# Loads for later stages begun in the first feed-forward instead of the opening, and identity matmuls in pauses of TensorE

**Profile.** The page is one execution under the profiler, slowest core; times in us unless marked ns, Lnnn a source line. Parts: engine busy times, 40 slices in busy tenths (PEclk is TensorE's granted clock), DMA queues, the critical chain, the costliest instruction groups (busy, mean ns, idle before and its releaser), DMA issues. The chain is left out here.

```text
span 2182.7 us, 37144 instructions
## 1 busy us (share of the span) xinstructions
PE 2103.3 (96%) x15744; PEld 1874.4 (86%) x15744; DVE 1617.4 (74%) x2326; ACT 972.5 (45%) x1345; POOL 2.3 (0%) x8
## 2 busy tenths in 40 slices
PE   7999999999999999999999799989999999999998
PEld 5899999887899999977999689889799986768886
DVE  3887877777787788775887778676787776667556
ACT  3434534427543454344434466344454454215443
POOL 0000000000000000000000000000000000000000
PEclk9999999999999999999999999999999999999999
DMA  9866688430689768733988211300388822305541
GB/s 394 331 240 248 235 313 337 155 116 1 248 350 360 298 274 323 309 134 145 366 327 307 67 59 59 136 23 3 126 333 349 339 98 78 116 31 210 209 177 39
DMA packets 65812, 450.83 MB, mean 207 GB/s; under 512 B 7959, under 2 KB 9240, under 8 KB 12696
## 3 DMA queue, kind: packets, MB, share of 16 engines
q1 hardware_dynamic: 65688, 449.11, 53.4%
HBM read 448.03 MB, written 1.05 MB: 206 GB/s over the span
## 5 line engine op out<-in xcount | busy, mean ns | idle before, releaser
L541 PEld LDWEIGHTS banks<-ffn_h_split,ffn_weights_split 128*128 128x128 f32 x6336 | 769.6, 192 | 13.4 <-DVE ffn_weights_split L632 4.7
L541 PE MATMUL banks<-ffn_h_split,ffn_weights_split 128*128 128x256 f32 x6336 | 773.6, 284 | 7.3 <-DVE ffn_h_split L653 6.0
L826 DVE TENSOR_TENSOR ffn_weights_split<-weight_ring,ffn_weights_split 128x2048 fp32r<-128x2048 f32 x223 | 510.4, 2289 | 222.2 <-ACT ffn_weights_split L715 222.2
L715 ACT CAST ffn_weights_split<-weight_ring 128x2048 fp32r<-128x2048 f32 x223 | 424.0, 1901 | 162.7 <-PE banks L559 153.1
L559 PE MATMUL banks<-ffn_weights_split,ffn_hidden_split 128*128 128x512 f32 x1512 | 356.8, 392 | 2.4 <-DVE ffn_hidden_split L752 2.4
L559 PEld LDWEIGHTS banks<-ffn_weights_split,ffn_hidden_split 128*128 128x128 f32 x1512 | 280.9, 189 | 59.2 <-DVE ffn_hidden_split L752 2.8
L782 DVE CUSTOM_DVE_ANT_0 weight_ring<-weight_ring,first_arena,cols 128x1024 f32<-128x1024 f32 x196 | 240.5, 1280 | 0.4 <-ACT first_arena L725 0.4
L679 ACT ACTIVATE ffn_arena<-banks 128x256 f32<-128x256 f32 x132 | 50.6, 383 | 417.3 <-PE banks L541 417.3
L514 PE MATMUL banks<-ffn_h_split,ffn_weights_split 128*128 128x512 f32 x352 | 124.7, 399 | 0.2 <-DVE ffn_h_split L653 0.2
L516 PE MATMUL banks<-ffn_h_split,ffn_weights_split 128*128 128x256 f32 x352 | 98.7, 280 | 0.0
L121 ACT CAST weight_ring_split<-weight_ring 128x2048 fp32r<-128x2048 f32 x34 | 64.5, 1905 | 56.1 <-DMA weight_ring<-in_weights 38.4
(11 more groups left out here) (414 smaller groups left out, 2632.2 us busy)
## 6 DMA issues: line engine op xcount, KB each, us to landing
weight_ring<-in_weights SPq DMA_DIRECT2D x407, 1024.0 KB, 5.0
first_arena<-in_norm_rows SPq DMA_DIRECT2D x12, 512.0 KB, 7.2
first_arena<-in_c_rows SPq DMA_DIRECT2D x4, 512.0 KB, 11.9
first_arena<-in_ctx_rows SPq DMA_DIRECT2D x2, 1024.0 KB
h<-in_ctx SPq DMA_DIRECT2D x1, 1024.0 KB, 17.2
side<-in_x SPq DMA_DIRECT2D x1, 1024.0 KB
x<-in_x_rows SPq DMA_DIRECT2D x1, 1024.0 KB
hyena_tables<-in_hy_filt SPq DMA_DIRECT2D x1, 1024.0 KB
```

Source lines behind the costliest of these rows:

```text
L541: last = nc.tensor.matmul(bank[:, half * T:half * T + T], w[:, x, sl], hs[:, k, y, :], start=(k == 0 and x + y == 0), stop=(k == DT - 1 an ...
L715: nc.scalar.copy(wsplit[:, c % S, 0, :], raw).then_inc(self.split_hi.sem, 1)
L826: nc.vector.tensor_tensor(wsplit[:, c % S, 1, :], core.wbuf[:, (self.first + at(c)) % NSLOT, :], wsplit[:, c % S, 0, :].bitcast(F32), ALU. ...
```

**Old kernel.**

- median of three runs: 2187.61 us (2186.68 to 2189.37)
- the profiled execution: time: 2184.68 us
- the profiled execution: span, first to last instruction: 2182.7 us
- TensorE busy: 2103.3 us (96%), 15744 matmul records
- VectorE busy: 1617.4 us (74%)
- ScalarE busy: 972.5 us (45%)
- DMA: 450.83 MB, mean 207 GB/s
- TensorE's mean granted clock: 0.993 of 2.4 GHz

**Reference program.**

```
block 1, layer 0: feed-forward (context, then latent), attention, feed-forward
block 1, layer 1: feed-forward, Fourier mix, feed-forward
block 2, layer 0: recurrent mixer (gated delta rule and gated linear attention), SwiGLU
block 2, layer 1: Hyena mixer (long convolutions), SwiGLU, final RMS norm
```

**Change tried.** Two things. First, `later` in the opening keeps only x by features. The rows of ctx, the rows of x and the six tables become `ahead` of the context's feed-forward, so SyncE issues them behind the chunks up to place `at(20)`; VectorE waits for all eight ahead of the tail's coefficients. They use the same semaphore as before. Second, the tail with a `context` runs 68 identity matmuls into bank 0 behind the context's transposes, once VectorE's first step has read bank 0, and ahead of the wait for `done`. A tail without `nxt` and with `turn_at` other than 0 ends with 14 identity matmuls into bank 3; there are four such tails, at the ends of the blocks ahead of the attention, the Fourier, the recurrent and the Hyena mixers. The 16 identity matmuls behind t = 0 stay.

```diff
@@ -266,6 +266,8 @@
             return
         if self.context is not None:
             self.context.pe_turn(pe)
+            pe.wait_ge(self.steps.sem, self.steps.base + 1)
+            self.pe_warm(core.ps[0][:, 0:P], 68)
             pe.wait_ge(self.context.done.sem, self.context.done.base + DT)
         if self.turn_at == 0:
             pe.wait_ge(self.unit_dve.sem, self.unit_dve.base + 1)
@@ -287,6 +289,8 @@
                 self.pe_warm(core.ps[7][:, T + P:2 * T], 4 if nxt is not None else 16)
         if nxt is not None:
             self.pe_warm(core.ps[3][:, 0:P], 8)
+        elif self.turn_at:
+            self.pe_warm(core.ps[3][:, 0:P], 14)
 
     def pe_warm(self, place, n):
 
@@ -457,7 +461,7 @@
 
 
     def __init__(self, core, h, f, tail, sides=None, refresh=None, modulate=None, vector=None, before=None,
-                 opening=None, split_next=False, ahead=(), wide=False):
+                 opening=None, split_next=False, ahead=(), needs_ahead=False, wide=False):
         self.wide, self.opening, self.split_next, self.ahead = wide, opening, split_next, ahead
         self.core, self.h, self.f, self.tail, self.sides, self.refresh = core, h, f, tail, sides, refresh
         self.modulate, self.vector, self.before = modulate, vector, before
@@ -470,6 +474,8 @@
         self.silu_ready, self.gated = take("ffn_silu_ready", FFT), take("ffn_gated", FFT)
         self.hid_hi, self.hid_ready = take("ffn_hidden_hi", FFT), take("ffn_hidden_ready", FFT)
         self.copied, self.summed = take("attn_exp", FFT if wide else 0), take("attn_p_ready", FFT if wide else 0)
+        self.ahead_loaded = take("inputs_loaded_ahead", 16 * len(ahead) if needs_ahead else 0)
+        self.needs_ahead = needs_ahead
         self.modulated = take("ffn_modulated", DT + 1 if modulate else 0)
         self.vector_loaded, self.vector_ready = take("vector_loaded", 16 if vector else 0), take("vector_ready", 2 if opening else 1 if vector else 0)
 
@@ -843,6 +849,8 @@
             add(FFT - 1)
         gate(FFT - 1), hidden_lo(FFT - 1)
         dve.wait_ge(used.sem, self.first + slots.total())
+        if self.needs_ahead:
+            dve.wait_ge(self.ahead_loaded.sem, self.ahead_loaded.base + 16 * len(self.ahead))
         tail.dve_coefficients(dve)
         if nxt is not None:
             if not nxt.tail.late:
@@ -3219,11 +3227,12 @@
                 opening = Opening(core, cpad, (core.col("c"), core.col("c_ctx")), core.col("mod_b0"), mods[0], partial, hf, scale_1,
                                   [(crow[(0, 0)], broadcast(0, "c_rows")), (crow[(0, 1)], broadcast(1, "c_rows"))],
                                   [(cols[:, :], a["cols"]), (selector[:, :], a["selector"]), (consts[:, :, :], a["consts"])],
-                                  (hf[:, :, :], a["ctx"]), [(xm, a["x"]), (cx, a["ctx_rows"]), (x[:, :, :], a["x_rows"])] + tables)
+                                  (hf[:, :, :], a["ctx"]), [(xm, a["x"])])
                 tail = Tail(core, "ln", cx, vec(0, 2, 1), 0.5 / ALPHA, tail_space(spread, mix),
                             modulation=(vec(0, 4, 1), vec(0, 3, 1)), affine=ln(0, 0), out=hc, late=True, spread=0, turn_at=0)
                 ctx_ffn = FeedForward(core, hf, f, tail, sides_of(0, crow), modulate=(xm, hf, vec(0, 1), vec(0, 0)),
-                                      opening=opening)
+                                      opening=opening, needs_ahead=True,
+                                      ahead=[(cx, a["ctx_rows"]), (x[:, :, :], a["x_rows"])] + tables)
                 tail = Tail(core, "ln", x, vec(0, 2), 0.5 / ALPHA, tail_space(spread, mix, rows),
                             modulation=(vec(0, 4), vec(0, 3)), affine=ln(0, 0), out=hf, rows=ln_rows(0, 0), late=True, spread=1)
                 run(core, opening, ctx_ffn, FeedForward(core, hf, f, tail, sides_of(1, crow), before=ctx_ffn))
```

**Forecast.** The prediction took TensorE, busy nearly throughout, with its pauses and slow-clock stretches, as the bound. Its terms -4.1 + 3.7 + 6.4 - 3.0 = +3.0 us, added to 2187.6, gave 2190.6 us, range 2185.0 to 2195.0.

**Outcome.** The edit hardly moved the run time (+0.28%).

The changed kernel takes 2194.17 us in the median of 20 runs (2189.57 to 2201.3), the kernel before 2188.76 us in 20 runs beside them (2185.23 to 2192.56). The ratio is 1.0028, with a 95% interval of 1.0021 to 1.0035: slower by 6.1 us (4.6 to 7.7), a little more than the 0.2% that the prediction took for no change. (The two medians themselves lie 5.4 us apart.) The profiled execution took 2193.31 us.

What follows compares the result with a forecast made beforehand.

Steps and rivals of the forecast that it cites:

- The opening: First feed-forward: with the transfers moved, weight 14 comes earlier and TensorE begins chunks 5 and 6 at 68.3 us, -4.1 us.
- Where the loads go: Moved loads issue after weight 35; six buffers cover the delay of weight 36, so cost zero, at most 6.5 us.
- The 68: Tail of the fifth feed-forward: 68 identity matmuls last 15.2 us, outlast the 8.8 us wait and delay the second transposes, +3.7 us.
- The 14, cost: At four stage ends TensorE becomes last at the barrier, so each next stage starts 1.6 us later, +6.4 us.
- rival C: The barrier doesn't wait for the 14 matmuls: +0 instead of +6.4, so -3.4 us, 2184.2 us; chance 0.10.
- The 14, return: Full clock at the Fourier start (1.7 us) and the Hyena start (1.3 us), none at the other two places: -3.0 us.
- Rival A: Fourier and Hyena starts: low clock comes from the stages' own work, so no 3.0 us return; +6.0, 2193.6 us; chance 0.18.
- Rival B: Opening: the stall passes to a later transfer or VectorE's chain sets the pace; +6.1 us or more, about 2194; chance 0.12.
- E: First feed-forward: the moved loads starve it, +6 us on top; chance 0.03.
- D: Faster by over 0.2%: C, and the recurrent stage's low clock vanishes through the shift; -6.8 us, 2180.8 us; chance 0.07.

Runs made afterwards that it cites:

- 14: The kernel before with only the four groups of 14 identity matmuls added, against the kernel before: ratio 1.0024 (1.0014 to 1.0033).
- the change again: The changed kernel run once more, unchanged, with a second trace, against the kernel before: ratio 1.0022 (1.0011 to 1.0032).
- the run with the loads and 36: The kernel before with the moved loads and 36 identity matmuls in place of 68, no groups of 14: ratio 0.9979 (0.9969 to 0.9989).

**Why the prediction was right or wrong.**

The forecast was 2190.6 us, "the same, a little towards slower", with a range of 2185.0 to 2195.0. Measured were 2194.17 us: inside the range, in the direction of the lean, but +6.1 us and not +3.0. The excess of 3.1 us takes it over the 0.2% bound. Of it, the opening's term accounts for 1.3 to 1.5, the return of the 14 for 0.7 (by the traces) to about 2 (by the timed runs); the other terms were off by 0.3 each, in opposite directions. Point by point:

- **The opening, -4.1.** The mechanism held: the issue at 42.0, no wait of the cast, 24 matmuls in one piece, chunks 5 and 6 at 68.3. The size was read from one trace that held the low clock of 68 to 72 us. Counted from TensorE's first feed-forward matmul it was 3.8 us in such an execution and 2.3 without it, and of six traces without the moved loads four were without. So the mean is near 2.8, and the run with the loads alone measured 2.6. So the term was mis-sized by 1.3 to 1.5.
- **Where the loads go, 0.** Right: no wait for a DMA from 100 to 200 us.
- **The 68, +3.7.** Right in mechanism: two records each, 15.35 us, transposes waiting for TensorE itself. The lag of the second transposes was 17.8 us in the trace I used, and 17.4 in the mean of the six traces with nothing in that pause (16.5 to 17.9, as the low clock there lasts more or less long), against 21.4 with the 68: +4.0. The 68 begin at 1220.37 us and not near 1218: the +2.4 of the attention stands ahead of them.
- **The 14, cost +6.4.** Each group delays its stage by 1.52 to 1.55 us (from the last transposes to the first matmul 2.93 became 4.46 ahead of the attention, 3.92 became 5.47 ahead of Hyena): 6.1 in all. The barrier does wait for the matmuls; rival C falls.
- **The 14, return -3.0.** Here the reading failed, though the number came out near: "after the pause of 1.9 us ahead of 968.77 the clock is 0.72 [...] At the other two places no loss follows the pause." I took what one trace showed for what every execution does. In the six traces without matmuls at the ends, the clock falls behind the 1.9 us pause in 6 cases of 18 (attention three, Fourier two, recurrent one), and at Hyena, whose pause is 2.9 us, in 6 of 6. With 7, 14 or 28 matmuls it falls at none of 28 starts. A fall is worth 1.7 us at the attention and the Fourier stage. At Hyena it is worth less: the first 144 matmuls took 18.51 us in the mean of the six traces with it and 17.57 in that of the seven without, 0.9, where I had put 1.3. At the recurrent start it cost nothing that the trace shows: in the run with the loads alone the first 32 records took 8.83 us in place of 7.15, but the next matmuls need `in_w_gate` from the DMA, for which all the other traces wait 0.9 to 2.5 us there, and this one doesn't wait at all: they begin 8.8 us behind the start of the stage, in the other traces 8.1 to 9.6. That makes a mean return of 5/6 x 1.7 + 0.9 = 2.3 us by these counts; the timed runs say about 1 (+5.2 with the 14 alone, 5.0 within the change, against a cost of 6.1), with some 2 us of uncertainty either way. That 3.0 lies so near to 2.3 is luck: the attention's falls, which I didn't count, stand in for those of the Fourier stage, which I counted in every execution.
- **The sum with means:** -2.8 + 4.0 + 6.1 - 2.3 = +5.0 by the traces, inside the measured 4.6 to 7.7.
- **Rival A** ("the pauses give nothing back", 2193.6 us) came near in number, as did B (about 2194 us), yet its reason falls: the clock at the starts of the Fourier and Hyena stages is full in all seven traces with the added matmuls, and both stages start with the same matmuls as before. The Trainium skill's rule that stood beside it (TensorE: Matmul & The Clock Gate, "HAM oscillation — how this bites in real kernels"), by which only longer gaps lose the clock, doesn't hold here: pauses of 1.9 us lost it in a third of the cases.
- **Rival B** (stall stays) and **E** (moved loads starve the feed-forward) are refuted by the timeline. **D** asked for the shift to remove the recurrent stage's low clock (1269 to 1276 us before); in the change's trace it is there, from 1275 to 1282 us.
- **The base.** The profiled execution of before (2184.68 us) was one of its fastest: median 2188.76. I noted the gap and called it no matter of the sum. It was: a trace with few low stretches outside the edit's places, and two within them that come only in some executions (near 68 and 969 us), is the wrong sample for what clock can be given back.

What stays open: whether the recurrent mixer takes longer behind groups of 14. Its column, less the 1.5 us of the group ahead of Hyena, is 541.0 to 544.7 in four traces with 14, and 537.7 to 542.7 in eight with none or 7. The ranges overlap and no run separates them. The two highest ("14" and "the change again") are the two traces with the longest waits for `in_w_gate` (2.48 and 2.13 us), and the only two in which the clock falls behind that wait: the 16 records that follow took 5.35 us instead of 3.67. The other two with 14 waited 1.50 and 1.46 us without a fall. So part of it is a wait for a DMA and a fall that comes in some executions; that the 14 lengthen the wait isn't shown, as two traces without them waited 1.92 and 1.99 us.

**What to carry to other kernels.**

Size filler matmuls by the data they wait beside, in the units of the trace: 36 that end inside an 8.8 us pause gave about 2 us, 68 took 4; 7 ahead of a barrier were free, 14 cost 1.5 us each time, though the clock was full behind both at every stage start. Before a low clock is priced, look at it in several executions of the same kernel: a fall after a short pause is an event with a chance, and one trace shows it as 0 or 1. Loads that nobody needs soon should not stand in the queue between the last free buffer and the first weight that must wait for one.

**What the runs showed of the hardware that was not expected.**

- Of pauses of TensorE of 1.9 us between busy stretches, 6 of 18 were followed by a granted clock of 0.5, worth 1.7 us of work each time; of those of 2.9 us (at Hyena), 6 of 6; with filler that left no more than 0.4 us at the barrier (1.3 us at Hyena), none of 28.
- Low clock ahead of a wait can cost nothing: in the run with the loads alone the clock fell at the recurrent start, and the 1.7 us took the place of the wait for `in_w_gate` (0.9 to 2.5 us in the other traces, none in this one).
- Low clock in the opening cost nothing: in several traces, that of the change among them, the clock was 0.5 from about 18 to 43 us, yet the first feed-forward matmuls and chunk 5 were on time (37.28 and 68.27 us with it, 37.39 and 68.12 in the run with the loads and 36, without it). TensorE waits for VectorE there: 4.61 us ahead of 37.28 in the change's trace.
- The same eight DMA issues took 12.1 us of SyncE's time with the DMA engines full (1.02 of their time, 32 to 44 us in before) and 4.1 us with them at 0.79 (119 to 123 us in the change). In the opening the last five took 2 us each, in the change 0.5.
